# Projection from host-transposed rows: norm by squares, GpSimd adds and ones-products

**Profile.** One profiled execution on the slowest core, in us unless ns is written; L12 is line 12 of the kernel. 1 busy time (PEld: TensorE's weight loads), 2 busy tenths in 40 slices (PEclk: granted clock), 3 DMA queues, 4 the chain that ended last, 5 costly groups with the idle time before them and its releaser, 6 DMA issues.

```text
span 1664.9 us, 34630 instructions; the slowest of 8 cores (1657.6 to 1664.9 us)
## 1 busy us (share of the span) xinstructions
PE 1553.6 (93%) x12112; PEld 953.7 (57%) x12112; DVE 627.0 (38%) x1161; ACT 988.3 (59%) x1398; POOL 66.6 (4%) x109
## 2 busy tenths in 40 slices
PE   5899999989999898999999999889999999999999
PEld 2444444458888686777677676644444444444444
DVE  4555555541344433212303324456543151250320
ACT  5767667769999797888788787742232040130220
POOL 0000000000000000000100001001010000000000
PEclk9999999999999999999999999999999999999999
DMA  9446654316545434324643115557381211201102
GB/s 294 126 111 143 148 140 119 117 49 141 129 96 135 113 71 107 79 65 107 174 102 111 68 51 178 186 177 202 127 279 63 74 54 44 83 26 60 42 13 76
DMA packets 65268, 186.56 MB, mean 112 GB/s; under 512 B 23040, under 2 KB 23680, under 8 KB 62720
## 3 DMA queue, kind: packets, MB, share of 16 engines
q1 hardware_dynamic: 60272, 154.86, 30.2%
q0 software_dynamic: 4832, 29.50, 9.5%
HBM read 178.17 MB, written 48.37 MB: 136 GB/s over the span
## 4 chain that ended last, share of the span: by engine, by line
PE 81%; ACT 6%; issue 4%; DMA 4%; DVE 3%; SPq 0%; ACTq 0%; DVEq 0%
PE psum L1503 14%; PE psum L1520 14%; PE psum L1613 13%; PE psum L1606 13%; PE psum L1562 6%; PE psum L1470 4%; PE psum L1589 3%; PE psum L1456 3%; PE psum L1575 3%; ACT arena L1081 2%; PE psum L1476 2%; PE psum L1549 2%; PE psum L1444 2%; ACT arena L1039 1%; DMA arena<-wch 1%
## 5 line engine op out<-in xcount | busy, mean ns | idle before, releaser
L1081 ACT ACTIVATE arena<-psum,arena 128x1024 bf16<-128x1024 f32 (+3 forms) x640 | 602.8, 990 | 111.2 <-PE psum L1503 105.8
L1503 PE MATMUL psum<-arena 128*128 128x256 bf16 x2176 | 343.1, 273 | 20.3 <-ACT arena L1081 17.7
L1520 PE MATMUL psum<-arena 128*128 128x129 bf16 x4352 | 356.1, 221 | 5.1 <-DVE arena L1256 2.6
L1520 PEld LDWEIGHTS psum<-arena 128*128 128x128 bf16 x4352 | 297.7, 98 | 32.0 <-issue 11.5
L1503 PEld LDWEIGHTS psum<-arena 128*128 128x128 bf16 x2176 | 197.3, 97 | 119.9 <-issue 38.9
L1126 ACT ACTIVATE arena<-psum 128x512 f32<-128x512 f32 x128 | 75.9, 597 | 317.6 <-PE psum L1606 301.1
L1606 PE MATMUL psum<-arena 128*128 128x512 bf16 x1024 | 223.6, 379 | 0.0
L1613 PE MATMUL psum<-arena 128*128 128x512 bf16 x1024 | 221.7, 379 | 0.0
L1613 PEld LDWEIGHTS psum<-arena 128*128 128x128 bf16 x1024 | 100.2, 98 | 120.8
L1606 PEld LDWEIGHTS psum<-arena 128*128 128x128 bf16 x1024 | 99.7, 98 | 118.0
L1562 PE MATMUL psum<-arena 128*128 128x512 bf16 x512 | 136.1, 384 | 13.9 <-DMA arena<-wch 8.0
(11 more groups left out here) (91 smaller groups left out, 1187.2 us busy)
## 6 DMA issues: line engine op xcount, KB each, us to landing
arena<-xkv SPq DMA_DIRECT2D x64, 512.0 KB, 5.5
arena<-wch SPq DMA_DIRECT2D x32, 768.0 KB, 5.7
w_b<-w POOLq DMA_DIRECT2D x32, 512.0 KB, 6.0
arena<-w_b SPq DMA_DIRECT2D x32, 512.0 KB, 12.1
arena<-x1s SPq DMA_DIRECT2D x32, 512.0 KB, 3.9
arena<-w_gc SPq DMA_DIRECT2D x16, 512.0 KB, 5.8
arena<-xkv SPq DMA_DIRECT2D x32, 256.0 KB, 5.0
x1s<-arena POOLq DMA_DIRECT2D x32, 256.0 KB, 4.3
```

The source lines that it names most:

```text
L1081: e.activation(out=PT[t % NPT][:, c0:1024], in_=psum[:, 1024 * sp + c0:1024 * (sp + 1)], func=AF.Exp, scale=SCALE, bias=biasv[:, bc:bc + 1 ...
L1503: ins = e.matmul(bank(2 * sp + i // 2)[:, 256 * (i % 2):256 * (i % 2) + 256], lhsT=KTg[g][:, h, r * 128:(r + 1) * 128], rhs=Qz[idx % 2][:, ...
L1520: ins = e.matmul(bank(4 + a // 3)[:, 129 * (a % 3):129 * (a % 3) + 129], lhsT=PT[t % NPT][:, a * 128:(a + 1) * 128], rhs=Vg[g][:, r, h * V ...
```

**Old kernel.**

| what | value |
|---|---|
| median of 3 runs | 1667.9 us (1665.01 to 1673.94) |
| the profiled execution's own time | 1667.75 us |
| its span on the slowest core | 1664.9 us |
| TensorE busy | 1553.6 us, 93% |
| ScalarE busy | 988.3 us, 59% |
| VectorE busy | 627.0 us, 38% |
| GpSimd busy | 66.6 us, 4% |
| DMA | 186.56 MB, mean 112 GB/s |

**Computes.**

```python
def rmsnorm(x, g):
    return x * lax.rsqrt(jnp.mean(x * x, axis=-1, keepdims=True) + EPS) * g

# x: (2, 8192, 1024), one layer
h = rmsnorm(x, norm1_g)
u, q, k, v, gl = jnp.split(h @ w_in, splits, axis=-1)       # 512, 512, 512, 512, 2048 wide
ya = causal_multiscale_pool(u, pool_w, pool_scale) @ w_branch_a
q, k = rmsnorm(q per 64 columns, q_norm_g), rmsnorm(k per 64 columns, k_norm_g)
yb = differential_attention(q, k, v, lam, lambda_init, subln_g) @ w_branch_b
g = sigmoid(gl + gate_b)                                     # one gate per branch
x = x + (g0 * ya + g1 * yb) @ w_out
x = x + square(relu(rmsnorm(x, norm2_g) @ w_ff1)) @ w_ff2
```

**Patch.** The host hands x over transposed, with the 1024 columns on partitions (`xT`, one 2 MB group of 512 rows loaded in four chunks of two column blocks), beside the core's own rows as before (`xown`) for the residual. For each chunk ScalarE squares it, GpSimd adds the two column blocks, and TensorE multiplies the sum with a matrix of ones, so that after four chunks every partition of a PSUM bank holds the sums of squares of the 512 rows; ScalarE makes the factor of it, and VectorE writes `hTs` in eight operations that multiply x by `norm1_g` (now a factor of a partition) and by the row factor. Transposes, weight casts by ScalarE and VectorE, and folds are gone; the GpSimd queue's DMA casts the weights to bf16. The V and K steps of a group alternate. The `fin` product alternates between two banks.

```diff
 def project(self):
+        load(0)
+        add("smalls")
+        add("wld", 0)
+        add("wld", 1)
+        load(1)
+        add("wld", 2)
+        for c in range(4):
+            sq(0, c)
+            age()
+        age()
+        age()
+        for kc in range(8):
+            scale(0, kc)
...
-            ps = [("v", r) for r in range(4)] + [("k", h) for h in range(4)] + [("k", None)]
+            for r in range(4):
+                ps += [("v", r), ("k", r)]
+            ps += [("k", None)]
             if g == 0:
-                ps = ps[:8]
+                ps = [("v", r) for r in range(4)] + [("k", r) for r in range(4)]
...
+            elif g < 13:
+                sq_at = {2 + c: [(g + 2, c)] for c in range(4)}
+                sc_at = {1: (g + 1, 2), 2: (g + 1, 1), 3: (g + 1, 2), 4: (g + 1, 1), 5: (g + 1, 1), 6: (g + 1, 1)}
...
-        for n in range(20):
-            t0 = 1 + 8 * n if n < 4 else 33 + 13 * (n - 4)
-            at(t0, lambda n=n: add("fold_ld", n))
-            for q in range(2):
-                at(t0 + 6 + q, lambda n=n, q=q: add("fold", n, q))
+        for n in range(12):
+            at(4 + 12 * n, lambda n=n: add("precast_mid", n, 4 + 12 * n))
 def sync_program(e):
                 if k == "xld":
+                        if x_before(g) is not None:
+                            e.wait_ge(ht_ok, scaled_at[(x_before(g), 2 * c + 1)])
+                        elif g == 1 and c == 0:
+                            e.wait_ge(w_in[1][1], 16)
+                        e.dma_start(out=xs[x_set(g)][c], in_=xT[g * 128:(g + 1) * 128, c * 1024:(c + 1) * 1024].rearrange("p (k t) -> p k t", t=512)
+                                    ).then_inc(x_in[x_set(g)][c], 16)
 def act_program(e):
+                if k == "sq":
...
+                    if q >= 2:
+                        e.wait_ge(part_ok, q - 1)
+                    e.activation(out=sqx[q % 2], in_=src, func=AF.Square).then_inc(sq_x, 1)
+                elif k == "rs":
...
+                    e.activation(out=row, in_=bank(6)[:, 0:w_], func=AF.Ln, scale=1.0 / D, bias=EPS).then_inc(ln_x, 1)
                     e.wait_ge(ln_x, n + 1)
+                    e.activation(out=row, in_=row, func=AF.Exp, scale=-0.5).then_inc(rs_x, 1)
 def pool_program(e):
+                if k == "wld":
+                    i = st[1]
+                    if i == 0:
+                        e.dma_start(out=cstv, in_=cst).then_inc(cst_in, 16)
+                    elif i == 1:
+                        e.wait_ge(x_in[0][3], 16)
+                    else:
+                        e.wait_ge(x_in[1][1], 16)
+                    for c in range(4):
+                        e.dma_start(out=wm[i][:, 2 * c:2 * c + 2, :], in_=w_qkv[i * 128:(i + 1) * 128, c * 1024:(c + 1) * 1024].rearrange("p (k c) -> p k c", c=512)
+                                    ).then_inc(w_in[i][c], 16)
+                elif k == "sq":
...
+                    e.tensor_tensor(out=parts[q % 2], in0=sqx[q % 2][:, 0, :], in1=sqx[q % 2][:, 1, :], op=ALU.add).then_inc(part_ok, 1)
 def dve_program(e):
+                        e.scalar_tensor_tensor(out=hTs[g % 2][:, kc, :], in0=xs[x_set(g)][kc // 2][:, kc % 2, :], scalar=g1, in1=rs_row,
+                                               op0=ALU.mult, op1=ALU.mult).then_inc(ht_ok, 1)
 def pe_program(e):
-                if k == "tp":
...
+                if k == "rmm":
...
+                        ins = e.matmul(bank(6), lhsT=ones, rhs=parts[q % 2], start=(c == 0), stop=(c == 3))
...
                 elif k == "fin":
-                    if p >= 1:
-                        e.wait_ge(ln_k, p)
+                    if p >= 2:
+                        e.wait_ge(ln_k, p - 1)
                     e.wait_ge(sq_ok, p + 1)
-                    e.matmul(bank(3), lhsT=blk64, rhs=sqs[p % 3], start=True, stop=True).then_inc(ss_mm, 1)
+                    e.matmul(bank(3 + 4 * (p % 2)), lhsT=blk64, rhs=sqs[p % 3], start=True, stop=True).then_inc(ss_mm, 1)
```

More of the change, by code:

```diff
@@ L88, in make_tiles, with x_set, x_before, x_next @@
     return tiles
+def x_set(g):
+    return g % 2 if g < 14 else 0
+def x_before(g):
+    return 14 if g == 15 else g - 2 if g > 1 else None
+def x_next(g):
+    return 15 if g == 14 else g + 2 if g < 13 else None
 TILES = make_tiles()
@@ L116, in project @@
         add = self.add
+        kq = self.pieces
         pend = []
-        scales = []
-        kq = self.pieces
+        young, old = [], []
+        self.chunks = []
+        self.stats = []
+        self.scaled = []
+        summed = {}
         def flush(keep):
@@ L153, in project, with load, sq @@
[L153 to L166, removed]
+        def load(g):
+            for c in range(4):
+                add("xld", g, c)
+        def sq(g, c):
+            add("sq", len(self.chunks))
+            young.append(len(self.chunks))
+            self.chunks.append((g, c))
@@ new lines, in sums, with age, scale @@
+        def sums(qs):
+            for q in qs:
+                g, c = self.chunks[q]
+                add("rmm", q)
+                summed[g] = summed.get(g, 0) + 1
+                if summed[g] == (2 if g == "halo" else 4):
+                    add("rs", len(self.stats))
+                    self.stats.append(g)
+        def age():
+            sums(old)
+            old[:] = young
+            young[:] = []
+        def scale(g, kc):
+            assert g in self.stats
+            add("scale", g, kc)
+            self.scaled.append((g, kc))
+            if g == "halo":
+                if kc == 7:
+                    add("hh")
+                return
+            nxt = x_next(g)
+            if nxt is not None and kc % 2 == 1:
+                add("xld", nxt, kc // 2)
+            if kc == 7:
+                add("hs", g)
@@ L173, in project @@
             if g == NG - 1:
[L174 to L180, removed]
+                ps = [ps[8]] + [ps[i] for i in (1, 0, 3, 2, 5, 4, 7, 6)]
+            sq_at, sc_at = {}, {}
+            if g == 0:
+                sq_at = {4 + c: [(1, c)] for c in range(4)}
+            elif g == 1:
+                sq_at = {1 + c: [(2, c)] for c in range(4)}
+                sc_at = {7: (2, 4), 8: (2, 4)}
+            elif g == 2:
+                sq_at = {c: [(3, c)] for c in range(4)}
+                sq_at.update({4 + c: [(4, c)] for c in range(4)})
+                sc_at = {5: (3, 2), 6: (3, 2), 7: (3, 2), 8: (3, 2)}
+            elif g < 13:
+                sq_at = {2 + c: [(g + 2, c)] for c in range(4)}
+                sc_at = {1: (g + 1, 2), 2: (g + 1, 1), 3: (g + 1, 2), 4: (g + 1, 1), 5: (g + 1, 1), 6: (g + 1, 1)}
+                if g == 6:
+                    sq_at.update({6: [("halo", 0)], 7: [("halo", 1)]})
+                if g == 7:
+                    sc_at.update({7: ("halo", 4), 8: ("halo", 4)})
+            elif g == 13:
+                sc_at = {1: (14, 2), 2: (14, 1), 3: (14, 2), 4: (14, 1), 5: (14, 1), 6: (14, 1)}
+            elif g == 14:
+                sq_at = {c: [(15, c)] for c in range(4)}
+                sc_at = {5: (15, 2), 6: (15, 2), 7: (15, 2), 8: (15, 2)}
+            done = {}
+            i = 0
             for p in ps:
@@ L192, in project @@
                     key(g, p[1])
[L193 to L214, removed]
+                age()
+                if i in sc_at:
+                    sg, n = sc_at[i]
+                    for _ in range(n):
+                        scale(sg, done.get(sg, 0))
+                        done[sg] = done.get(sg, 0) + 1
+                for what in sq_at.get(i, ()):
+                    sq(*what)
+                if g == 4 and i == 0:
+                    add("xld", "halo", 0)
+                if g == 3 and i == 0:
                     add("lam")
-                if g == NG - 1 and i == 5:
+                if g == NG - 1 and i == 0:
+                    add("bias")
+                if g == NG - 1 and i == 4:
                     add("zero_qz")
@@ L221, in project @@
                     add("precast_early", early.pop(0), 4 * g - 1)
[L222 to L230, removed]
+                i += 1
             if g == 0:
+                age()
+                age()
+                for kc in range(8):
+                    scale(1, kc)
                 add("late_consts")
         flush(0)
-        assert not early and not scales
+        assert not early and not young and not old and len(self.scaled) == 136
     def start_job(self, j):
@@ L637, in din @@
         return nc.dram_tensor(name, shape, F32, kind="ExternalInput").ap()
-    xkv = din("xkv", [SEQ, D])
-    xhalo = din("xhalo", [256, D])
+    xT = din("xT", [NG * 128, 4096])
+    xTh = din("xTh", [128, 2048])
+    xown = din("xown", [2048, D])
     biastab = din("biastab", [128, NDIST * 16])
@@ L678, in sem @@
             return es.enter_context(nc.semaphore(name))
-        x_in = [sem(f"x_in{i}") for i in range(3)]
+        x_in = [[sem(f"x_in{i}{c}") for c in range(4)] for i in range(2)]
+        xh_in, hth_in = sem("xh_in"), sem("hth_in")
```

(201 more changed lines are left out.)

101 lines of the change are left out of this document (18 added, 83 removed).

**After the run.** Run time stayed within half a per cent, up by 0.35%.

The changed kernel takes 1674.5 us in the median (1668.3 for the kernel before beside it), ratio 1.0035 with a 95% interval of 1.0025 to 1.0046: about 6 us slower. Executions in which one die's cores show a lower granted clock and which take some per cent longer are left out of all ratios and ranges; of the run that moves one line two of four remain, too few for an interval.

What follows compares the result with a forecast made beforehand. TensorE was taken to set the pace of the projection, until about 355 us. From 1668 us, 25 won in the groups, 17 lost at the start and 4 won in attention gave 1656 us, range 1638 to 1675.

Steps and rivals of the forecast that it cites:

- The start's loss: Before group 1: GpSimd issues all three weight loads before its first add; group 1 starts at about 57 us, 17 us lost.
- Fifteen groups: Projection after the start: transposes and their wait leave TensorE, ones-products come; 1.6 us less a group, 25 us won.
- Attention and after: In attention the folds leave VectorE, which mostly wasn't awaited: 4 us won.
- The strongest way to the other side: Projection: GpSimd's adds slow VectorE's scalings, groups keep 20 us, the start's loss stands alone; about 1681 us; slower given 0.20.

**Why the prediction was wrong.**

The forecast was 1656 us, 25 us won in the steady groups, 17 lost at the start, 4 won in attention. The change made the kernel 6 us slower (1674.5 us), and the main cause is the start: GpSimd's in-order list puts the adds of group 0 behind weight loads that wait for transfers, so that TensorE begins its V products at 45.7 us in place of 17.3. This was shown by moving the query weights' issue behind those adds, and nothing else: first V product at 27.9 us, attention at 358.2 in place of 376.8, and 1660.4 and 1659.4 us, where the kernel before took 1664.3 to 1668.1 on the same chip. Of the 18.5 us between forecast and result, 16.3 are the start, 4.6 the groups, and attention gave 2.3 back (on the slowest core).

- **The start's loss, put at 17 us: the step that failed.** The mechanism was the one named (GpSimd issues all weight loads before its first add), its size was twice that: group 1 began at 74.4 us, not 57, against 41.1 before, a loss of 33.3 us. The sum took 7 MB at the 332 GB/s of a stretch in which many loads ran at once, 21 us. Here three loads wait for one another: group 0's x landed at 16.4 us, the key weights' half was awaited until 26.5, the half of group 1's x until 35.2, so 35 us in place of 21: from 1 to 35 us the profile counts 5.97 MB at 176 GB/s, about half the rate of the sum. With weights that needed no cast and half the bytes read, the start was 5.7 us shorter; with the query weights' issue behind the adds, 17.8. Then from the first V product to group 1 the forecast allowed 22 us and it took 28.7 (23.8 in the kernel before): the first eight products came at the pace of the scalings (0.66 us apart), and at the end TensorE stood waiting for two of group 1's adds (1.8 and 2.3 us) and then for its norm and first scaling (2.8 us).
- **Fifteen groups, put at 25 us won, 1.6 each.** 20.4 were, and that this is near is in part luck, since two errors work against each other. The forecast read an even step of 20 us from windows 10 and 20 us wide; by the starts of its V products the kernel before needed 24.4, 24.0 and 20.8 us for groups 1, 2 and 3 (41.1, 65.5, 89.5, 110.3) and 20.7 for a late one. A late group now takes 18.5 us, so the gain is 2.2 us and not 1.6. That agrees with the transposes' 2.4 us and their wait of about 0.7 (11.4 us in all) less four ones-products, which between other products take 0.22 us each (111.06 to 111.27 us); what the alternating V and K steps and the second bank add, no run separates. Against this, groups 1, 2 and 3 now take 24.6, 26.0 and 23.2 us (74.4, 99.0, 125.0, 148.2), 4.6 us more than before: the first products of groups 2 and 3 came at the pace of scalings that the plan puts at the end of the group before, and TensorE's granted clock fell after such waits (0.56 in the mean of 105 to 110 us, 0.67 of 130 to 135, so part of each at the 1.2 GHz level; TensorE was busy 2.9 us of the 5 before each).
- **Attention and after, put at 4 us won** because VectorE no longer multiplies weights by `norm1_g` there. 6.3 were on the slowest core; no run puts these multiplications back alone, so that they are the reason is not shown.
- **The strongest way to the other side** was said to be GpSimd's adds slowing VectorE until the groups keep their 20 us, with about 1681 us. The slowing is real (0.94 us a scaling in the mean, in place of 0.745 when the adds were taken out), but the groups did not keep 20 us. Without GpSimd's adds, and with four more products a group, the late groups took 18.4 us against 18.5, and the kernel 1649 us, since group 0 no longer stood behind the weight issues (first V product at 20.8 us). The kernel did end slower, but for the other reason.
- **The slowest core counts.** First V products lie between 40.1 and 45.7 us over the cores (17.1 to 18.4 before), spans between 1656.2 and 1671.5. The median span of the eight cores rose by only 2.3 us (1661.8 to 1664.1), that of the slowest by 6.6. The start alone does not explain this spread: with the query weights' issue moved, first V products lay within 1.7 us and spans still 12.2 us apart.

The GpSimd order can be read from the trace alone: two squares of group 0 were ready by 10.7 us, their adds ran at 37.3 us, and in between stood only weight issues. The Trainium skill, "PSUM — Partial Sum Buffer", section "Engine vs sequencer instructions", calls the queues of ScalarE, VectorE and GpSimd strict FIFO; the trace agrees, with 27 us between ready and run.

What stays open: why x of group 0 needs until 15 us even where the weights are not cast, and why the cores' spans differ so, was not tried; nor was a plan with earlier scalings for groups 2 and 3.

**What to carry to other kernels.**

An engine that both computes and issues transfers must not have a waiting issue ahead of the first work on the critical chain: write down each engine's list in order and see what stands before the first add. Price a start with dependent transfers as a sum of their latencies read from the trace, not as bytes over the rate of a full stretch, and add what the slowest core loses. Read a step from the starts of one instruction, not from wide windows. Here 20 us won over fifteen groups were less than the 33 us of one bad fill of the pipeline.

**What the hardware showed beyond that.**

The mean of 0.94 us for a scaling hides two kinds. Shortest, median and longest in ns, for the scalings of the changed kernel and for those with GpSimd's adds taken out:

```profile
L1264 DVE SCALAR_TENSOR_TENSOR arena<-arena x128: 735/744/1781, 44.8 to 354.3; 128x512 bf16<-128x512 f32 x128
```

```profile
L1257 DVE SCALAR_TENSOR_TENSOR arena<-arena x128: 740/744/753, 19.9 to 327.7; 128x512 bf16<-128x512 f32 x128
```

In the trace 23 of the 128 scalings take about 1.76 us, each of them beside an add of GpSimd, and the other 105 about 0.74, as all do without the adds; the like operation with one input in PSUM takes 0.752 us at most in the changed kernel. The Trainium skill, "GPSIMD Engine Reference", section "Specifications", says that GpSimd's SBUF interfaces are shared with VectorE, with contention for VectorE instructions with two SBUF inputs; the runs agree, and put it at about 1 us for a scaling that is caught, 0.2 us in the mean.

The casting loads kept the DMA engines full at a low rate. While only they ran, the key weights above all (17 to 26.5 us of the changed kernel), the profile counts:

```profile
DMA packets 632, 1.14 MB, mean 120 GB/s; under 512 B 76, under 2 KB 76, under 8 KB 632
...
q0 software_dynamic: 625, 1.14, 98.6%
```

The packets of the GpSimd queue (q0) fill 98.6% of the time of the 16 DMA engines. The bytes are those written: with weights that were not cast and half the bytes read, this queue's 37.98 MB stayed as they were, while the core's HBM reads fell from 178.70 to 175.55 MB.

TensorE's granted clock (last but two of the columns) fell after the stall at the end of group 0, where TensorE was busy 2.2 and then 1.0 us of 5. It read 1.00 throughout this part of the kernel before.

```profile
50.00:55.00 5.00, 4.92 (x13) 1.71 (x13) 1.51 (x4) 0.00 (x0) 0.00 (x0) 1.00 1.00 338
55.00:60.00 5.00, 5.00 (x25) 2.24 (x23) 1.53 (x3) 0.11 (x1) 0.00 (x0) 1.00 0.30 80
...
65.00:70.00 5.00, 2.19 (x10) 0.71 (x8) 1.50 (x2) 4.48 (x7) 2.24 (x3) 1.00 0.00 0
70.00:75.00 5.00, 0.96 (x2) 0.20 (x2) 1.49 (x3) 1.23 (x2) 1.12 (x1) 0.68 0.01 2
75.00:80.00 5.00, 4.46 (x9) 1.07 (x10) 4.24 (x8) 0.00 (x0) 0.00 (x0) 0.50 0.54 111
```

From 75 to 80 us it is 0.50, the 1.2 GHz level, and one product shows about 0.6 us in place of 0.38. The Trainium skill, "TensorE: Matmul & The Clock Gate", Part 1, names just these two levels, the lower one after idleness; the rows agree. Before the first fall the row reads 1.00 although products between 50 and 55 us took twice the time of those from 55 to 60 (13 against 25 in full slices): here, at the start of the program, the pace of the products tells more than this column.
